# Another job order for the five engines of a fused pooling and attention layer

## The edit

The five lists are replaced; the jobs in them, and so the instructions, are the same. DMA: the table's load stands behind the store of the bias row and weight tile 6, the residual's ahead of weight tile 15. TensorE: the transposes of v follow u3 directly, the first tiles are a0 then a1, and most scores and transposes stand about half a tile further back. ScalarE: k is taken first, and the weight tiles are rounded at other places. VectorE and GpSimd follow; GpSimd subtracts the same weight tiles as before. In the lists `split.N` is the split of weight tile N, `take.X` moves tile X out of PSUM, `pooled.G` and `window.G` belong to the pooling group G, `bias`, `add`, `merge`, `max`, `total`, `low`, `rest_*`, `band_*`, `sum`, `gate` and `mix` are the steps of an attention unit.

```diff
--- before.py
+++ after.py
@@ -83,42 +83,42 @@
 
 
 SYNC_ORDER = jobs("""
-    weights.4 weights.5 table weights.6 row weights.7 weights.8 bias weights.9 weights.10
-    weights.11 weights.12 weights.13 weights.15 weights.14 weights.16 weights.17 resid
-    weights.18 weights.19 weights.21 weights.20 weights.22 norm weights.24 weights.23 weights.25
+    weights.4 weights.5 row weights.6 table weights.7 bias weights.8 weights.9 weights.10
+    weights.11 weights.12 weights.13 weights.14 resid weights.16 weights.15 weights.17
+    weights.19 weights.18 weights.20 weights.21 weights.22 norm weights.24 weights.23 weights.25
 """)
 TENSOR_ORDER = jobs("""
-    tile.u3.0 tile.u3.1 tile.a1.0 values scores.0.0 tile.a0.0 scores.0.1 tile.a0.1 tile.a1.1
-    scores.1.0 tile.q3.0 tile.q2.0 tile.q2.1 tile.q3.1 scores.1.1 transpose.0 tile.u2.0
-    tile.u2.1 tile.u1.0 tile.u0.0 scores.2.0 tile.a2.0 tile.u1.1 scores.2.1 weigh.0 tile.u0.1
-    transpose.1 tile.a3.0 tile.a2.1 scores.3.0 tile.a3.1 tile.p3.0 scores.3.1 transpose.2
-    weigh.1 tile.p3.1 tile.p2.0 tile.p2.1 linear.3 tile.p1.0 tile.p1.1 transpose.3 linear.2
-    weigh.2 tile.p0.0 linear.1 linear.0 tile.p0.1 weigh.3
+    tile.u3.0 tile.u3.1 values tile.a0.0 scores.0.0 tile.a0.1 tile.a1.0 scores.0.1 tile.a1.1
+    scores.1.0 tile.q2.0 tile.q2.1 tile.q3.0 tile.q3.1 scores.1.1 tile.u2.0 tile.u2.1
+    transpose.0 scores.2.0 tile.u0.0 tile.u1.0 tile.u1.1 scores.2.1 transpose.1 tile.u0.1
+    scores.3.0 weigh.0 tile.a3.0 tile.a2.0 tile.a2.1 tile.a3.1 scores.3.1 tile.p3.0 weigh.1
+    transpose.2 tile.p3.1 tile.p2.0 tile.p2.1 linear.3 linear.2 tile.p1.0 weigh.2 transpose.3
+    tile.p1.1 tile.p0.0 linear.1 tile.p0.1 weigh.3 linear.0
 """)
 SCALAR_ORDER = jobs("""
-    split.4 split.5 maps split.6 take.q0 split.7 take.k take.v take.q1 split.8 values take.u3
-    split.9 split.10 split.11 take.a0 exp.0 split.12 norm.0 take.a1 take.q2 high.0 split.13
-    take.q3 pooled.3 take.u2 split.14 exp.1 split.15 double split.16 norm.1 copy.0 pooled.2
-    high.1 take.u1 exp.2 take.u0 take.a2 split.17 mix.0 norm.2 take.a3 pooled.1 high.2 copy.1
-    split.18 take.p3 exp.3 take.p2 norm.3 pooled.0 gated.3 split.19 take.p1 high.3 mix.1 copy.2
-    gated.2 split.20 split.21 tail gated.1 take.p0 split.22 mix.2 copy.3 gated.0 mix.3 split.23
+    split.4 split.5 take.k split.6 take.v take.q0 take.q1 maps take.u3 values take.a0 split.7
+    double split.8 split.9 exp.0 split.10 split.11 norm.0 split.12 take.q2 take.q3 take.a1
+    split.13 high.0 take.u2 exp.1 norm.1 split.14 tail take.u1 pooled.3 high.1 copy.0 pooled.2
+    split.15 exp.2 split.16 take.a2 take.u0 split.17 norm.2 pooled.1 take.a3 copy.1 mix.0 high.2
+    take.p3 exp.3 take.p2 split.18 gated.3 norm.3 split.19 high.3 mix.1 pooled.0 copy.2 gated.2
+    split.20 take.p1 gated.1 take.p0 split.21 mix.2 gated.0 copy.3 mix.3 split.22 split.23
     split.24 split.25
 """)
 VECTOR_ORDER = jobs("""
-    split.4 constants maps take.q0 take.k take.q1 bias.0.0 add.0.0 bias.0.1 add.0.1 merge.0
-    max.0 split.9 take.a0 values total.0 bias.1.0 split.10 add.1.0 take.a1 bias.1.1 add.1.1
-    pooled.3 merge.1 max.1 low.0 take.q2 take.q3 rest_high.0 rest_low.0 bias.2.0 split.14
-    add.2.0 pooled.2 total.1 bias.2.1 add.2.1 merge.2 max.2 sum.0 low.1 rest_high.1 gate.0
-    bias.3.0 total.2 add.3.0 pooled.1 take.a2 rest_low.1 bias.3.1 add.3.1 low.2 take.a3 merge.3
-    max.3 take.p3 rest_high.2 split.18 total.3 pooled.0 gated.3 sum.1 rest_low.2 take.p2 gate.1
-    take.p1 gated.2 low.3 rest_high.3 sum.2 rest_low.3 gated.1 split.19 take.p0 gate.2 split.20
-    gated.0 split.21 tail split.22 sum.3 gate.3 split.23 split.24 split.25
+    split.4 constants take.k take.q0 maps take.q1 values bias.0.0 add.0.0 bias.0.1 add.0.1
+    merge.0 max.0 take.a0 pooled.3 split.9 total.0 split.10 bias.1.0 add.1.0 bias.1.1 add.1.1
+    take.q2 take.q3 merge.1 max.1 take.a1 low.0 rest_high.0 total.1 bias.2.0 add.2.0 rest_low.0
+    bias.2.1 pooled.2 add.2.1 split.14 merge.2 max.2 rest_high.1 sum.0 low.1 bias.3.0 pooled.1
+    add.3.0 rest_low.1 total.2 take.a2 bias.3.1 add.3.1 gate.0 take.a3 merge.3 max.3 sum.1 low.2
+    rest_high.2 total.3 take.p3 gate.1 gated.3 rest_low.2 take.p2 pooled.0 split.18 gated.2
+    rest_high.3 low.3 sum.2 rest_low.3 take.p1 gate.2 gated.1 split.19 take.p0 split.20 gated.0
+    split.21 sum.3 gate.3 split.22 tail split.23 split.24 split.25
 """)
 GPSIMD_ORDER = jobs("""
-    split.5 split.6 split.7 split.8 window.3 split.11 split.12 band_high.0 split.13 window.2
-    band_low.0 split.15 pooled.3 split.16 window.1 band_high.1 band_low.1 split.17 band_low.2
-    window.0 mix.0 pooled.2 band_high.2 gated.3 pooled.1 pooled.0 mix.1 band_high.3 gated.2
-    band_low.3 gated.1 mix.2 gated.0 mix.3
+    split.5 split.6 window.3 split.7 split.8 split.11 split.12 split.13 window.2 band_high.0
+    band_low.0 window.1 band_high.1 pooled.3 split.15 band_low.1 split.16 window.0 split.17
+    mix.0 pooled.2 band_low.2 band_high.2 gated.3 pooled.1 band_high.3 mix.1 gated.2 band_low.3
+    pooled.0 gated.1 mix.2 gated.0 mix.3
 """)
```

## The program it belongs to

```python
h = x @ w_in
u_pool, g_pool, q, k, v, g_attn = jnp.split(h, IN_SPLITS, axis=-1)
y_pool = multiscale_pool(u_pool, pool_w, pool_scale) * silu(g_pool)   # windows 2, 4, 8, 16, then a linear map per group
y_attn = sliding_window_gqa(q, k, v, sinks, rel_bias) * silu(g_attn)  # window 128, 8 query heads, 2 key heads, softmax with sinks
y = concatenate([y_pool, y_attn], -1) @ w_out
return layer_norm(DEEPNORM_ALPHA * x + y, ln_g, ln_b)
```

## Baseline

| | before |
|---|---|
| time, median of 3 runs | 113.12 us (113.06 to 113.72) |
| profiled execution: its own time, and its span on the slowest core | 114.15 us, 112.1 us |
| PE (TensorE) busy | 97.9 us, 87% |
| DVE (VectorE) busy | 87.2 us, 78% |
| ACT (ScalarE) busy | 66.1 us, 59% |
| POOL (GpSimd) busy | 58.7 us, 52% |

### Profiler output for the unedited kernel

The page is one execution under the profiler, slowest core; times in us unless marked ns, Lnnn a source line. Parts: engine busy times, 40 slices in busy tenths (PEclk is TensorE's granted clock), DMA queues, the critical chain, the costliest instruction groups (busy, mean ns, idle before and its releaser), DMA issues.

```text
span 112.1 us, 1824 instructions; the slowest of 8 cores (109.8 to 112.1 us)
## 1 busy us (share of the span) xinstructions
PE 97.9 (87%) x641; PEld 88.7 (79%) x641; DVE 87.2 (78%) x142; ACT 66.1 (59%) x143; POOL 58.7 (52%) x56
## 2 busy tenths in 40 slices
PE   4899999999799999995999949999599999999500
PEld 3498799999689999994789739999586888899500
DVE  0424858783979998978999999999999809969780
ACT  4307497668999876379988937699682136000020
POOL 3200000279689999995988816949957020005050
PEclk9999999999999999999999999999999999999996
DMA  2999999999875257889770019069303950000324
GB/s 67 244 248 310 311 296 320 342 255 248 248 228 190 38 218 184 298 268 284 155 243 15 0 22 335 23 197 276 91 0 85 279 197 0 6 0 0 127 106 141
DMA packets 6228, 19.32 MB, mean 172 GB/s; under 512 B 675, under 2 KB 1740, under 8 KB 6092
## 3 DMA queue, kind: packets, MB, share of 16 engines
q1 hardware_dynamic: 6220, 19.21, 58.1%
HBM read 18.15 MB, written 1.06 MB: 171 GB/s over the span
## 4 chain that ended last, share of the span: by engine, by line
PE 32%; DVE 28%; DMA 19%; issue 7%; ACT 6%; POOL 5%; SPq 0%; DVEq 0%; ACTq 0%
DMA w_stage<-weights 16%; PE acc L552 6%; PE acc L554 6%; PE acc L553 6%; PE acc L432 5%; DVE head_stage L918 4%; DVE w_lo L782 3%; DMA head_stage<-head 3%; DVE scores L830 3%; PE t_ps L598 3%; DVE scores L846 2%; DVE k L794 2%; POOL mix_lo L1077 2%; DVE rest L881 2%; DVE scores L836 2%
## 5 line engine op out<-in xcount | busy, mean ns | idle before, releaser
L432 PE MATMUL acc<-x_lo,w_hi 128*128 128x256 f32 (+5 forms) x136 | 38.8, 289 | 0.0
L432 PE MATMUL acc<-x_hi,w_lo 128*128 128x256 f32 (+5 forms) x136 | 38.7, 289 | 0.0
L432 PE MATMUL acc<-x_hi,w_hi 128*128 128x256 f32 (+5 forms) x136 | 37.6, 295 | 0.4 <-ACT x_hi L612 0.4
L1041 POOL TENSOR_TENSOR w_lo<-w_stage,w_hi 128x1024 fp32r<-128x1024 f32 x10 | 25.6, 2567 | 20.1 <-ACT w_hi L612 20.0
L432 PEld LDWEIGHTS acc<-x_hi,w_hi 128*128 128x128 f32 x136 | 25.8, 192 | 2.1 <-ACT x_hi L612 1.1
L432 PEld LDWEIGHTS acc<-x_hi,w_lo 128*128 128x128 f32 x136 | 26.2, 193 | 0.0
L432 PEld LDWEIGHTS acc<-x_lo,w_hi 128*128 128x128 f32 x136 | 26.2, 193 | 0.0
L612 ACT ACTIVATE w_hi<-w_stage 128x1024 fp32r<-128x1024 f32 x22 | 22.7, 1052 | 5.5 <-DMA w_stage<-weights 4.5
L782 DVE TENSOR_TENSOR w_lo<-w_stage,w_hi 128x1024 fp32r<-128x1024 f32 x12 | 15.6, 1318 | 3.4 <-ACT w_hi L612 3.2
L552 PE MATMUL acc<-w_hi,mix_hi 128*128 128x512 f32 (+1 forms) x32 | 11.9, 371 | 0.0
L554 PE MATMUL acc<-w_hi,mix_lo 128*128 128x512 f32 (+1 forms) x32 | 11.7, 366 | 0.0
(11 more groups left out here) (117 smaller groups left out, 200.4 us busy)
## 6 DMA issues: line engine op xcount, KB each, us to landing
w_stage<-weights SPq DMA_DIRECT2D x22, 512.0 KB, 5.5
head_stage<-head SPq DMA_DIRECT2D x7, 448.0 KB, 9.7
head_stage<-x_rows SPq DMA_DIRECT2D x1, 1024.0 KB, 7.3
head_stage<-ln_g SPq DMA_DIRECT2D x1, 512.0 KB, 5.2
head_stage<-ln_b SPq DMA_DIRECT2D x1, 512.0 KB, 6.9
out<-head_stage SPq DMA_DIRECT2D x1, 512.0 KB, 2.7
table_sb<-table SPq DMA_DIRECT2D x1, 390.5 KB, 14.2
bias<-scratch SPq DMA_DIRECT2D x2, 192.0 KB, 6.2
```

Of the source, the lines that this page charges most:

```text
L432: return mm(to, w[:, i % RING, k * P:(k + 1) * P], x[:, k, first:], start=start, stop=stop)
L1041: tt_(out=w_lo[:, i % RING, :], in0=w_stage[:, (i - HT) % STAGES, :], in1=w_hi[:, i % RING, :].bitcast(F32), op=ALU.subtract).then_inc(w_s ...
```

## Expected

TensorE was taken as the limit from 27 to 85 us, with only its standing time to be won and VectorE nearly full. 113.1 + 1.7 (start) - 3.2 (shorter waits) = 111.6 us, range 109.9 to 114.4 us.

## Timing with the edit

Run time went up by 4.3%.

The changed kernel took 118.48 us (median of 4 runs, 117.59 to 118.81) against 113.42 us of the kernel before beside it: a ratio of 1.043, 95% interval 1.034 to 1.051. It is 4.3% slower here. The profiled execution took 118.25 us, with a span of 116.2 us on its slowest core (112.1 us before). Ratios and intervals here leave out executions in which one die, or one core, made the run far longer than its kernel's fastest; where that hides something, the execution is told of by its own time.

The account below looks back on a forecast made before the run.

Parts of the forecast that it names:

- A loss of 1.7 us at the start: Start: TensorE stands about 1 us at v's transposes and 0.7 us before the first scores' second half; 1.7 us lost.
- Two holds of VectorE by GpSimd: GpSimd's weight-tile subtractions no longer hold pooled.2 and the third unit's merge, about 1.7 us each, 3.4 us of VectorE time.
- the three waits of 4.2 us: TensorE's waits for VectorE and GpSimd from 27 to 85 us (1.5, 1.4, 1.3 us) shorten by about 3.2 us.
- the forecast 1.5 us net gain: Whole kernel: 1.7 us lost at the start against 3.2 us won in TensorE's waits, 113.1 to 111.6 us.
- The tail behind the last matmul: Kernel's end, behind the last matmul: keeps its order, with no term in the sum.
- The other side: VectorE stays full, holds move to the sinks' copy, pooled.3 and pooled.1; 1.7 us loss stays, 114.8 us; no own chance given.

## Afterwards

### Why the prediction was wrong

The prediction was 111.6 us, a gain of 1.3%; the measured time was 118.48 us against 113.42 us, a loss of 4.3%.

The main cause of the loss: VectorE runs its list in order; the change left its copy of the sinks, which needs the table, ahead of the taking of k, and moved the table's load behind the store of the bias row, from an issue at 7.6 to 8.2 us to one at about 14 us. At the same time TensorE's tile a0, which needs k's bank, moved ahead of a1. On the one long core of the traced execution the table landed at 26.5 us, just after GpSimd had begun to subtract a weight tile (26.1 us), so the copy of 8 columns took 1.98 us instead of 0.18 us. k's low part was done at 30.7 us, TensorE stood 3.57 us, and then ran half a tile at 1.2 GHz, which cost 1.29 us more. By an estimate from these rows the held copy is 1.8 us of the 3.57 us (1.98 less 0.18) and the late landing the rest. The other seven cores span 109.5 to 111.8 us, that one 116.2 us, and the slowest core is the time. Shown by forcing it and undoing it: with the table one weight tile later still the kernel took 119.25 us, and with the copy moved behind k and q0 in that same kernel 114.33 us, beside 113.8 us of the kernel before.

How often a table lands that late differed from run to run with the schedule unchanged: 5 of 32 core executions were over 115 us when the change was first measured, at least one in each run, and 1 of 56 when it was measured again, where it took 113.23 us, 0.7% faster than before (0.989 to 0.997). In the traced executions the tables landed at 23.0 to 26.5 us and at 23.0 to 25.4 us. What set the two measurements apart, the chip or anything else, was not found.

Point by point:

- *A loss of 1.7 us at the start: about 1 us ahead of the transposes of v and 0.7 us ahead of the first unit's second scores.* The transposes of v waited 0.5 us on the long core and not at all on core 1, one of the two shortest, where the second scores waited 1.06 us. What was missed is the wait right behind them, for k's bank: 3.57 us. The prediction took it that ScalarE, which now takes k first, sets when k is free, and forgot VectorE's list, where the copy of the sinks still stands first. It did name that copy as one that GpSimd might now hold, but not as the head of the chain to tile a0. This is the step that failed.
- *Two holds of VectorE by GpSimd go, 3.4 us of VectorE's time, and the three waits of 4.2 us shrink by about 3.2 us.* The two named holds went, but others came in their place. In the old order three VectorE operations from 45 to 70 us were held: the pooled part of group 2 (2.13 us), the merge of the third unit (1.87 us) and the pooled part of group 1 (1.95 us). In the new one the first two are free and others are held, on core 1:

```profile
51.37 0.47 DVE L918 SCALAR_TENSOR_TENSOR head_stage<-win_a,u_ext 128x256 f32<-128x256 f32 x1
...
53.37 0.64 DVE L846 TENSOR_SCALAR scores<-scores,table_sb 128x128 f32<-128x128 f32 x1
...
60.07 2.92 DVE L881 TENSOR_TENSOR rest<-pt_lo,table_sb 64x512 fp32r<-64x512 f32 x1
...
64.49 1.90 DVE L912 SCALAR_TENSOR_TENSOR mix_a<-av_sum,gate_a 128x256 f32<-128x256 f32 x1
```

  The last two began while GpSimd subtracted weight tiles (60.06 and 63.72 us, 2.4 us each); such a `rest` takes 0.69 us alone. Of the three waits, the one for GpSimd's band went on every core and the one for `rest` fell from 1.5 to 0.9 us, but the one for the scores grew from 1.4 to 2.1 us on that core, so 4.2 us became 3.0 us: 1.2 us less and not 3.2 us. The 4.2 us were also read on core 0 alone; six other cores of the kernel before waited 0.4 to 2.1 us for GpSimd's part of tile a1's weights, which core 0 did not. Of the forecast 1.5 us net gain, 0.4 us came where long cores were rare (medians of 113.23 against 113.67 us; 0.8 us by the ratio of 0.993).
- *The tail behind the last matmul keeps its order.* It did: from the last matmul's start to the end of the span it was 109.5 to 116.2 us on the long core and 105.0 to 112.1 us before, 6.6 and 7.1 us.
- *The other side: the holds only move, the start's loss stays, 114.8 us.* Half of its mechanism is what happened: the three operations that it named were held, the copy of the sinks (1.98 us on the long core; in the old order too it was held, by up to 2.2 us, but early enough to stop nothing) and the pooled parts of groups 3 and 1 (1.59 and 1.27 us on core 1). But it had neither the wait for k nor the clock, and its time is 3.7 us short.
- *The range of 109.9 to 114.4 us* was drawn from a sum over one core. It had no term for a transfer whose landing differs between cores (23.0 to 26.5 us for the table) under a metric that takes the slowest of eight.

The hold of the copy fits what the Trainium skill states (SBUF — State Buffer, Who interferes with whom): VectorE in a two-port mode and GpSimd take a shared port pair for a whole instruction, and the second to come waits. The traces agree: the copy took 1.98 us behind GpSimd's start and 0.18 us ahead of it. The clock fits TensorE: Matmul & The Clock Gate of the Trainium skill (What's actually happening), where an idle array is at 1.2 GHz and activity brings back 2.4 GHz; here it fell after 3.57 us of standing and was full again from about 34 us.

Two things together are shown to make the long cores: a table that lands late, and the copy ahead of k in VectorE's list. With the table early and the rest of the new order kept the kernel took 113.47 us against 113.67 us, with no core over 112.6 us; with the table latest but the copy behind k, 114.33 us. That a0 ahead of a1 is needed too is not shown. The old order with the load at its new place took 114.86 us against 114.8 us, but its traced tables landed by 24.6 us. There tile a1 needs the bank of q0, which VectorE takes behind the same copy and the split of the pooling's map weights. By an estimate from rows (a landing at 26.5 us, 1.98 us for the held copy, 0.69 us and 0.86 us for the next two jobs) q0 would be out at 30.0 us, where a1 started at 27.2 to 28.9 us, so the old order would wait too, only less.

### What to carry to other kernels

When an order list is changed, follow each transfer that was moved to its first consumer, and look at what stands behind that consumer in its engine's list: a small job waiting at the head (0.18 us of copying here) delays everything behind it. Give such a job a place behind the work that the bottleneck needs next: here that took away the dependence on the landing (114.33 us instead of 119.25 us, within 1% of the kernel before). On eight cores with the slowest as the metric, judge a transfer by its latest landing, not by that of the profiled core, and look at the spans of all cores before any other view.

### What the runs showed of the hardware

- A cliff: two landings 0.7 us apart (25.8 and 26.5 us) gave k 2.5 us apart, because the later one fell behind GpSimd's start. With the table one tile later still, copies at 26.13 and 26.24 us on two cores, ahead of and behind that start, gave waits of 0.44 and 3.19 us.
- A wait of 3.57 us cost 1.29 us more in clock, but the clock does not fall by the length of the wait alone. With the table one tile later still, two cores stood 3.19 and 3.21 us and began tile a0 at 30.82 and 30.68 us. One ran the next 12 matmuls at full clock (1.56 us) and the other at half (2.73 us); they span 114.6 and 117.2 us, and the lower clock came to the first one too, about 1.5 us later.
- Useless work made a kernel faster: 18 matmuls in a wait of some 3 us took the time from 119.25 to 117.59 us, since TensorE kept its full clock. The same 18 matmuls where no such wait was (in the changed kernel) gave 119.37 us against 114.8 us of before.
- The same program and data gave a core over 115 us in each of 4 runs, and in one of 7 when measured again.
